# A two-layer decoder step without the matmuls whose results nobody reads

**Profile.** How to read it: one execution, slowest core, us unless ns; L and a number is a source line. 1 busy time by engine, 2 the same in 40 slices (tenths; PEclk the granted TensorE clock), 3 DMA queues, 4 the chain that set the end, 5 groups by cost and what they waited for, 6 DMA issues and landing times.

```text
span 1706.4 us, 20982 instructions
## 1 busy us (share of the span) xinstructions
PE 1427.8 (84%) x8820; PEld 722.6 (42%) x8820; DVE 378.3 (22%) x896; ACT 232.5 (14%) x456; POOL 96.4 (6%) x188
## 2 busy tenths in 40 slices
PE   8999999998687677678799999999997767776773
PEld 6675557453232132223575555475533212321330
DVE  1144431241110111011410443301511011101105
ACT  2222112111000010000122221012110000000100
POOL 2122100000000000000011220000000000000000
PEclk9999999999988899888899999999999888978987
DMA  9334645959999999999524435459699999999992
GB/s 359 143 126 131 224 185 244 395 207 429 427 426 429 429 426 429 428 427 428 240 99 148 143 112 175 161 230 376 253 384 427 428 428 428 428 429 427 428 429 120
DMA packets 60093, 536.84 MB, mean 315 GB/s; under 512 B 5534, under 2 KB 22974, under 8 KB 26880
## 3 DMA queue, kind: packets, MB, share of 16 engines
q1 hardware_dynamic: 56368, 523.80, 74.6%
q0 software_dynamic: 1936, 5.88, 1.1%
q10 hardware_dynamic: 1728, 6.29, 1.0%
HBM read 523.46 MB, written 12.49 MB: 314 GB/s over the span
## 4 chain that ended last, share of the span: by engine, by line
PE 48%; DMA 47%; DVE 3%; ACT 1%; issue 1%; SPq 0%; POOL 0%; ACTq 0%; DVEq 0%
DMA W<-in_experts 45%; PE ps L608 13%; PE ps L657 7%; PE ps L636 7%; PE ps L919 5%; PE ps L623 2%; PE ps L899 2%; PE ps L757 1%; PE ps L582 1%; DMA scr<-in_memory 1%; PE ps L690 1%; PE ps L787 1%; PE ps L673 1%; PE ps L779 1%; PE ps L596 1%
## 5 line engine op out<-in xcount | busy, mean ns | idle before, releaser
L919 PE MATMUL ps<-W,scr 128*32 128x512 f32 x1536 | 216.9, 700 | 94.4 <-DMA W<-in_experts 92.2
L608 PE MATMUL ps<-XT,W 128*128 128x288 f32 x896 | 225.5, 414 | 11.4 <-DMA W<-in_first 8.0
L608 PEld LDWEIGHTS ps<-XT,W 128*128 128x128 f32 x896 | 172.6, 194 | 61.0 <-issue 8.3
L1512 DVE TENSOR_TENSOR scr<-scr,ps 128x512 f32<-128x512 f32 x16 | 11.0, 688 | 712.1 <-PE ps L919 712.1
L919 PE MATMUL ps<-scr 128*32 128x512 f32 x768 | 108.8, 695 | 67.0 <-DMA scr<-in_experts 67.0
L899 PE MATMUL ps<-scr,X 128*128 128x128 f32 (+1 forms) x864 | 160.6, 316 | 0.0
L919 PEld LDWEIGHTS ps<-W,scr 128*32 128x32 f32 x1536 | 47.6, 121 | 241.2 <-DMA W<-in_experts 144.2
L899 PEld LDWEIGHTS ps<-scr,X 128*128 128x128 f32 (+1 forms) x864 | 124.4, 196 | 54.4 <-issue 20.4
L919 PE MATMUL ps<-MEMB,scr 128*32 128x512 f32 x768 | 112.5, 731 | 24.2 <-DMA MEMB<-in_experts 24.2
L636 PE MATMUL ps<-W,MEMB 128*128 128x512 f32 x256 | 113.4, 596 | 0.5 <-ACT XT L1007 0.5
L919 PEld LDWEIGHTS ps<-scr 128*32 128x32 f32 x768 | 23.4, 117 | 144.3 <-DMA scr<-in_experts 101.9
(11 more groups left out here) (256 smaller groups left out, 1193.1 us busy)
## 6 DMA issues: line engine op xcount, KB each, us to landing
W<-in_experts SPq DMA_DIRECT2D x96, 2048.0 KB, 35.5
scr<-in_experts SPq DMA_DIRECT2D x48, 2048.0 KB, 36.2
MEMB<-in_experts SPq DMA_DIRECT2D x48, 2048.0 KB, 32.7
W<-in_dense SPq DMA_DIRECT2D x32, 2048.0 KB, 9.3
scr<-in_memory SPq DMA_DIRECT2D x32, 1024.0 KB, 10.4
out_gla_s<-scr SPq DMA_DIRECT2D x8, 512.0 KB, 3.1
GB<-in_ln_g ACTq DMA_DIRECT2D x6, 512.0 KB, 4.3
GB<-in_ln_b ACTq DMA_DIRECT2D x6, 512.0 KB, 5.5
```

Source lines behind the costliest of these rows:

```text
L608: last = mm(bank[:, 0:NT], w[:, k, a:a + P], XT[:, k, :], start=(k == 0), stop=(k == KC - 1))
L919: last = mm(ps[j * CAP:(j + 1) * CAP, bank, :], x[:, k, j * CAP:(j + 1) * CAP], w[:, j, i, c * HALF:(c + 1) * HALF], start=(part % 4 == 0 ...
```

**Timings so far.**

| | before |
|---|---|
| median time (3 runs) | 1716.79 us (1712.63 to 1717.51) |
| the profiled execution's own time | 1708.22 us |
| its span in the trace | 1706.4 us |
| mean granted clock of TensorE | 0.928 of full speed |
| PE busy | 1427.8 us, 84% of the span |
| DVE busy | 378.3 us, 22% |
| ACT busy | 232.5 us, 14% |
| chain that ended last | PE 48%, DMA 47%, DVE 3%, ACT 1% |
| matmuls of line 582 in that chain | 1.2% of the span |

**Computes.**

```python
for l in range(DEPTH):                      # DEPTH = 2
    if l % 2 == 0:                          # layer 0: HGRN2 (4 heads, 128x128 state) and a short convolution
        q, f, i, g, bg, cg, h = jnp.split(x @ w_in_a[j], EVEN_SPLITS, axis=-1)
        o_a, s_a = hgrn2_mix(q, f, i, g, lb[j], gnorm_a[j], s_hgrn[j])
        o_b, buf = short_conv_mix(bg, cg, h, conv_w[j], s_conv[j])
        mix = jnp.concatenate([o_a, o_b], axis=-1) @ w_out_a[j]
    else:                                   # layer 1: GLA (4 heads, 128x256 state)
        q, k, v, g, gz = jnp.split(x @ w_in_c[j], ODD_SPLITS, axis=-1)
        o_c, s_c = gla_mix(q, k, v, g, gz, w_gk2[j], b_gk2[j], gnorm_c[j], s_gla[j])
        mix = o_c @ w_out_c[j]
    x = layer_norm(DN_ALPHA * x + mix, ln_g[l, 0], ln_b[l, 0])
    x = layer_norm(DN_ALPHA * x + memory_attention(x, mem_k[l], mem_v[l], w_mq[l], w_mo[l]), ...)
    x = layer_norm(DN_ALPHA * x + hier_moe(x, w_grp[l], b_grp[l], w_er[l], b_er[l],
                                           w_gate[l], w_up[l], w_down[l]), ...)
```

**Modification.** All matmuls whose results are not read go: the helper `keep_warm` with its calls in the mixer (before the second half of the sample states in the heads of layer 1, and after the last head of both layers), in the router (before and after the logits of a prompt tile, and before the gather), and the 18 matmuls ahead of layer 1. Waits and all other instructions stay in their order.

```diff
-            def keep_warm(n, bank=0, what=None):
-
-                for _ in range(n):
-                    mm(ps[:, bank, :], ones[:], X[:, 0, 0:HALF] if what is None else what, start=True, stop=True)
...
                     for b in range(DB):
                         if l and b == DB // 2:
-                            keep_warm(2, 2)
                             pe.wait_ge(S("state_half"), count_at("state_half", l, h + 1))
...
                 pe.wait_ge(S("state_new"), count_at("state_new", l, HEADS))
-                keep_warm(2)
                 pe.wait_ge(S("rms"), count_at("rms", l, HEADS))
...
                 run_jobs(stage, xt)
-                if t != PT_:
-                    keep_warm(1)
                 if t == PT_:
                     pe.wait_ge(S("router_in"), 16 * 3 * (l + 1))
...
                 for t in ORDER:
                     logits(l, t)
-                    if t != PT_:
-                        keep_warm((1, 5)[t])
                 pe.wait_ge(S("assigned"), count_at("assigned", l, 1))
...
                 last.then_inc(S("counts"), 1)
-                keep_warm(1)
...
                 if l + 1 < DEPTH:
-                    for _ in range(18):
-                        mm(ps[:, 2, 0:NT], ones[:], carry[:], start=True, stop=True)
                     run_jobs(("xt", 3 + 3 * l))
```

**Effect.** The edit cost 1.7% of the run time.

The changed kernel takes 1743.84 us (median of four runs, 1741.62 to 1745.88) against 1715.39 us for the kernel before on the same chip (1712.63 to 1717.51). The ratio is 1.0168, with a 95% interval of 1.0149 to 1.0186: about 28 us, or 1.7%, slower. The mean granted clock of the profiled execution fell from 0.928 to 0.896.

What follows compares the result with a forecast made beforehand. A serial chain was taken to bound the kernel: PE with DVE and ACT in mixers and attention, DVE in the router, then streamed expert weights. Cost 12 minus gain 6 made it 6 us slower: 1722 us, range 1710 to 1733.

Steps and rivals of the forecast that it cites:

- a cost of 12 us at a low clock: Whole kernel: 5 us in each layer's router, 10 us in all, plus about 2 us in layer 1's mixers.
- a gain of 6 from fillers that no longer run: Router 2 us, heads of layer 1's mixer 3.5 us, and a small gain where layer 0's mixer ends: about 6 us.
- Clock as the cost: PE's clock falls without fillers, work behind runs slower, and the late router delays the expert stream by as much.
- The router's cost, "5 us a layer": Clock falls in over 5 us idle ahead of ranks: ranks and counts about 1 us longer, half-slowed gather some 4 us.
- Layer 1's mixer, "about 2 us more" against a gain of 3.5: Fewer full products cost about 2 us; first head wins nothing, two low-clock heads gain 3.5 us from removed fillers.
- The end of the mixers, "a small gain": Where layer 0's mixer ends, removing the filler gives a small gain, counted within the about 6 us.
- The filler ahead of the last tile's logits, a gain of 1.0 us a layer: Router: this filler starts only after the copy it should cover; removal gains about 1.0 us a layer, 2 us in all.
- The fillers ahead of layer 1: They run while DVE normalizes and the clock falls to 0.50 there anyway; removing them is worth nothing.

**Why the prediction was right about the cause and wrong by a factor of five in its size.**

The main cause is TensorE's granted clock. Without the fillers it fell from 1.00 (2.4 GHz) to 0.50 (1.2 GHz) where they had stood, in a wait of PE for DVE or ACT or in the work just beside it, and the real work that followed took up to twice as long. The fillers took hardly any time that the waits did not take anyway, apart from one or two microseconds in a few places. The number that shows it: the first gather of the experts' tokens took 8.82 us at 1.00 with the fillers and 15.04 us at 0.50 without. With the routers' fillers put back alone the kernel took 1728.11 us, 1.0102 of the original, with the mixers' alone 1726.56 us, 1.0095, and with all of them out it is 1.0168; each of the two has its own stretches at their old length and the other's as slow as in the changed kernel.

The forecast was 1722 us, in a range of 1710 to 1733, as a cost of 12 us at a low clock (10 in the two routers, 2 in layer 1's mixer) less a gain of 6 from fillers that no longer run. Measured was 1743.84 us, beside 1715.39. Point by point:

- **Clock as the cost: right.** PE loses its clock in or beside the gaps, and the expert stream, which waits for the first products, passes the delay on. DMA moved next to nothing while the gather ran.
- **The router's cost, "5 us a layer": too small, and the gap was misplaced.** Half of the gather was expected at half speed; all of it was. The routers grew by 7.7 and 6.9 us, and the first 32 expert products behind the gather, in no term of the sum, took 5.46 us for 3.64. The fall was expected in the 5 us of idle time ahead of the ranks. In the changed kernel it came before that, in the 0.88 us of idle time ahead of the transposes of the last tile, and with the five fillers of the long gap alone put back the kernel still took 1740.2 us: the clock came back and fell again within the gather. A third gap, of 0.92 us between the counts and the gather, was enough by itself to lose the gather: with every other filler of the router in place and only that one out, the gather took 14.54 us and the kernel 1738.68 us. With that one and the five in, the kernel took 1726.06 us.
- **Layer 1's mixer, "about 2 us more" against a gain of 3.5: the step that failed worst.** It grew by 11.3 us. I compared the filler's 1.98 us with the 1.66 us that DVE needs, found nothing to win, and did not ask what runs next. After 1.85 us of idle time the clock was at 0.50, and the three pieces of work behind it took 3.77, 2.29 and 8.63 us for 1.99, 1.24 and 7.03. The next two heads lost less than the first (1.3 and 3.0 us, against 4.4; the last lost 2.6), because there the clock had already fallen at the same place in the kernel before; the rows from which I took a gain were of such a head. The gain was not there: before, the filler ran at half and the work behind it at nearly full speed (2.19, 1.24 and 7.03 us in the second head); without the filler that work ran at half (3.77, 2.29 and 8.84 us).
- **The end of the mixers, "a small gain": wrong in sign.** The output projection started 0.4 us sooner after the states in layer 0, but its first half took 16.58 us for 13.90; the stretches from there to the router grew by 2.5 and 2.1 us.
- **The filler ahead of the last tile's logits, a gain of 1.0 us a layer: taken back.** Without it the logits ran at half speed, 3.63 us for 1.87.
- **The fillers ahead of layer 1: right.** The projection behind them is as long without them, 97.3 us for 97.2, since the clock is at 0.50 when it starts in both kernels: the fillers ended at 830 us, the projection began at 840 us, and the normalization in between gave PE little to do. No run had only these put back.

Two terms stand where no filler is near, and the forecast had none for them. The start was 1.8 us later in the profiled execution; in the other runs it came anywhere between the two, so I put it down to no filler. The last stretch grew by 4.1 us. Of this 1.3 us are the first expert products behind the second gather, 4.95 us for 3.64, and about 2.8 are the last expert unit and the last scatter (3.14 us for 1.92 and 5.43 for 3.89), which fell into a stretch at half speed. This goes with the routers' fillers: the stretch took 468.7 to 468.8 us in the kernel before and in the two runs in which both gathers ran at full speed, and 470.6 to 473.0 us in the five in which they did not. How a late gather comes to slow the last unit, and why the fall comes at one time and not another within a stream that alternates between the two speeds, was not tested.

The Trainium skill, in "TensorE: Matmul & The Clock Gate", section "Part 1: The HAM clock gate", says that half rate is the default and that activity releases it. The traces agree for the five fillers between the last tile's logits and the ranks: with these alone put back the clock went from 0.50 to 0.98 while they ran. But not all work of PE did so here: in the gather PE was busy for 4.00 of every 4.00 us, and the clock stayed at 0.50 or fell to it.

**What to carry to other kernels.**

A matmul that nobody reads is not priced by its own time but by the clock of what stands behind the wait: before taking one out, list the work after it to the next place where the clock would be up anyway, and count it at half speed. Then look at the granted clock on either side of each filler and take them out one by one, for they are worth very different amounts: here one of 1.1 us ahead of the gather was worth some 11 us in the two layers with the others in place, the ones around the logits at most 0.6 us a layer, and the eighteen ahead of layer 1 nothing that the timelines show: they ended some 10 us before the projection began, and the clock was at 0.50 by then.

**What the runs showed of the hardware that was not expected.**

- Being busy did not hold PE's clock in this kernel. With a filler just ahead of it the gather ran at 1.00 to its end (8.71 to 8.82 us); after 0.92 us of idle time instead the clock fell to 0.50 within the gather's first microsecond (layer 0) or some 2.3 us into it (layer 1) and stayed there to the end, PE busy throughout. In the kernel before, too, the clock fell in the second and third head of layer 1 (at about 991 and 1025 us) while PE was busy without a break.
- In the changed kernel 15 us of gather did not bring the clock back; the expert products behind it did, between 388 and 392 us. Ahead of layer 1 it came back while the input projection ran: 0.50 in the stretch from 853.2 to 857.2 us, 0.98 in the next.
- In each head of layer 1 the clock was lost at a wait of 1.85 us that follows a group of small matmuls: in the first head some 0.6 us into the wait, in the last 0.3 us behind its end. It then stayed at half for some 10 us (about 977 to 987 us in the first head).
